# The projection's last tile is turned and convolved earlier, and the recurrence's first products wait for four constants

**Profiler page.** One profiled execution on the slowest core, in us unless ns is written; L12 is line 12 of the kernel. 1 busy time (PEld: TensorE's weight loads), 2 busy tenths in 40 slices (PEclk: granted clock), 3 DMA queues, 4 the chain that ended last, 5 costly groups with the idle time before them and its releaser, 6 DMA issues. The chain is left out here.

```text
span 6243.4 us, 153672 instructions
## 1 busy us (share of the span) xinstructions
PE 5548.6 (89%) x66428; PEld 3421.0 (55%) x66428; DVE 3091.6 (50%) x7020; ACT 1888.7 (30%) x4296; POOL 804.5 (13%) x896
## 2 busy tenths in 40 slices
PE   5999996898798699997989999959898987999979
PEld 1444443888666455554434444448886654555544
DVE  0233333444475677775312333344445675777733
ACT  0111111333255544442111111123333553444411
POOL 0000000444240000000000000023342300000000
PEclk9999997999899899998999999979999998999999
DMA  7311112222311200002441111132222121000043
GB/s 245 111 53 51 50 50 70 88 77 82 99 41 40 66 12 12 13 13 87 148 144 49 50 50 50 47 91 90 77 73 78 56 62 29 13 14 12 11 151 114
DMA packets 336940, 416.38 MB, mean 67 GB/s; under 512 B 103958, under 2 KB 263958, under 8 KB 335246
## 3 DMA queue, kind: packets, MB, share of 16 engines
q1 hardware_dynamic: 317360, 332.27, 16.5%
q0 software_dynamic: 18864, 74.33, 3.6%
q10 hardware_dynamic: 48, 0.05, 0.0%
HBM read 263.23 MB, written 143.33 MB: 65 GB/s over the span
## 5 line engine op out<-in xcount | busy, mean ns | idle before, releaser
L585 PE MATMUL a_ps_p<-a_w,a_hT 128*128 128x512 f32 (+1 forms) x3808 | 1604.5, 582 | 0.6 <-DVE a_hT L439 0.6
L585 PEld LDWEIGHTS a_ps_p<-a_w,a_hT 128*128 128x128 f32 x3808 | 720.6, 190 | 846.7 <-issue 819.5
L2238 PE MATMUL t_ps_s<-l_kT_all,t_qT 96*32 96x288 f32 x12288 | 884.8, 413 | 15.0 <-DMA t_qT<-mla_q 15.0
L2180 DVE CUSTOM_DVE_ANT_0 t_raw<-t_ps_s,t_zero 128x576 f32<-128x576 f32 x768 | 566.4, 737 | 320.7 <-PE t_ps_s L2238 307.7
L2158 ACT ACTIVATE t_raw<-t_raw,t_top 128x576 f32<-128x576 f32 x768 | 586.0, 764 | 16.8 <-issue 1.4
L2196 DVE STREAM_TRANSPOSE t_probsT<-t_raw 128x576 f32<-128x576 f32 x768 | 587.8, 766 | 0.1
L397 ACT ACTIVATE a_proj<-a_ps_p 128x512 f32<-128x512 f32 (+1 forms) x238 | 139.4, 586 | 1320.0 <-PE a_ps_p L585 1313.5
L2238 PEld LDWEIGHTS t_ps_s<-l_kT_all,t_qT 96*32 96x32 f32 x12288 | 334.2, 109 | 284.4 <-issue 50.6
L2536 PE MATMUL e_ps_y<-e_w,e_mT 128*128 128x512 f32 x1088 | 477.6, 597 | 13.1 <-DMA e_w<-w_out 13.1
L2264 PE MATMUL t_ps_o<-t_probsT,l_v_all 128*64 128x128 f32 x6912 | 418.9, 275 | 77.7 <-DVE t_out L2206 77.7
L2264 PEld LDWEIGHTS t_ps_o<-t_probsT,l_v_all 128*64 128x64 f32 x6912 | 376.2, 137 | 167.4 <-DVE t_probsT L2196 122.8
(11 more groups left out here) (299 smaller groups left out, 8175.3 us busy)
## 6 DMA issues: line engine op xcount, KB each, us to landing
s_feat<-conv_rwkv SPq DMA_DIRECT2D x68, 704.0 KB, 5.1
m_w<-w_mod SPq DMA_DIRECT2D x12, 2048.0 KB, 8.0
a_w<-w_in SPq DMA_DIRECT2D x12, 2048.0 KB, 18.6
conv_rwkv<-a_cv SPq DMA_DIRECT2D x34, 640.0 KB, 2.9
feat_attn<-a_fT SPq DMA_DIRECT2D x34, 576.0 KB, 3.4
a_x<-stream SPq DMA_DIRECT2D x34, 512.0 KB, 3.8
e_x<-stream POOLq DMA_DIRECT2D x34, 512.0 KB, 6.2
e_mix<-mix_tok SPq DMA_DIRECT2D x34, 512.0 KB, 5.6
```

Source lines behind the costliest of these rows:

```text
L585: mm = nc.tensor.matmul(ps_p[c % 4][:, 0:hi - lo], hT[:, k, :], w[:, k, lo:hi], start=(k == 0), stop=(k == KD - 1))
L2180: nc.vector.tensor_tensor_reduce(raw[:, u % N_RAW, j, :, :], ps_s[:, n % SLOTS, :, 0:HALF * W], zero[:, :, :], -1.0, 3.0e38, ALU.add, ALU. ...
L2238: mm = nc.tensor.matmul(ps_s[rows, n % SLOTS, a, 0:HALF * W], qT[:, t % 2, 2 * hp + e, j * W:(j + 1) * W], kT[:, a * HALF:(a + 1) * HALF, ...
```

**Starting point.**

| | before |
|---|---|
| median of 3 runs | 6272.78 us (6262.04 to 6273.84) |
| profiled execution | 6244.82 us, span 6243.4 us |
| PE busy | 5548.6 us (89%) |
| DVE busy | 3091.6 us (50%) |
| ACT busy | 1888.7 us (30%) |
| POOL busy | 804.5 us (13%) |
| granted TensorE clock, mean | 0.96 |

**Task.**

```python
def split_proj(x, cond, l, P):
    mod = jax.nn.silu(cond) @ P['w_mod'][l] + P['b_mod'][l]
    shift, scale, gate = jnp.split(mod, 3, -1)
    h = rms_norm(x, P['norm_w'][l]) * (1 + scale) + shift
    return jnp.split(h @ P['w_in'][l], SPLIT_POINTS, -1), gate
...
    r, k, v = jnp.split(centred_conv(jnp.concatenate([r, k, v], -1), P['rwkv_conv'][l]), 3, -1)
...
def rwkv_mixer(r, k, v, wd, ad, g, s0, l, P):
...
    w_log = -jax.nn.softplus(-(P['rwkv_w0'][l] + jnp.einsum('btl,dlc->btdc', jnp.tanh(wd), P['rwkv_w_up'][l]))) - 0.5
    decay = jnp.exp(-jnp.exp(w_log.astype(f32)))
    a = jax.nn.sigmoid(P['rwkv_a0'][l] + jnp.einsum('btl,dlc->btdc', ad, P['rwkv_a_up'][l]))
    kk = heads((k * P['rwkv_k_k'][l]).astype(f32), N_RWKV)
    kk = kk / jnp.maximum(jnp.sqrt(jnp.sum(kk * kk, -1, keepdims=True)), 1e-12)
...
    s_fin, ys = lax.scan(rwkv_step, s0.astype(f32), seq)
```

**Modification.** In the projection, groups 0 and 1 of the last tile's turning stand on TensorE between its chunk 3 and chunk 4, and their copies and edges come on VectorE right behind the convolution of tile 14. The key sum of tile 14 stands behind chunk 4, and the convolution and finish of tile 15 ahead of the norms of the last tile. In the recurrence the constants have three counters: `early_in` (the two low-rank weights, the parameters, the reset mask), `const_in` (four more) and `lev_in` (the 16 level masks). The first products wait for the first counter alone. VectorE makes the biases and the cumulative sum of the first tile ahead of the identities and the masks.

```diff
@@ -340,8 +340,8 @@
                                        (COL["krope"], COL["gm"], d["krope_tok"][t * P:(t + 1) * P, :])):
                         sp.dma_start(to, proj[:, t % 2, lo:hi]).then_inc(tok_out[t % 2], 16)
                 store_conv(NT - 3)
+                store_conv(NT - 2)
                 store_features(NT - 1)
-                store_conv(NT - 2)
                 store_conv(NT - 1)
                 for p in range(2):
                     n = (NT + 1 - p) // 2
@@ -411,10 +411,11 @@
                         act.drain()
                     for c in range(4, N_CHUNK):
                         evacuate(t, c)
+                        if t == NT - 1 and c == 4:
+                            kk_roots(NT - 3)
                     act.drain()
-                kk_roots(NT - 3)
+                kk_roots(NT - 2)
                 norm_roots(NT - 1)
-                kk_roots(NT - 2)
                 kk_roots(NT - 1)
 
             @block.vector
@@ -438,6 +439,13 @@
                             dve.wait_ge(xT_done, t * 2 + (k // 4 + 1))
                         nc.vector.tensor_scalar(hT[:, k, :], ps_x[k // 4][:, k % 4, :], mod[:, g, 1, k:k + 1],
                                                 mod[:, g, 0, k:k + 1], ALU.mult, ALU.add).then_inc(hT_done, 1)
+
+                def copy_recurrent(t):
+                    own = cT[:, t % 2, :, :]
+                    dve.wait_ge(turn_done, t * ng + 1)
+                    nc.vector.tensor_copy(own[:, 0:4, 1:P + 1], ps_t[0][:, :, :]).then_inc(fT_done, 1)
+                    dve.wait_ge(turn_done, t * ng + 2)
+                    nc.vector.tensor_copy(own[:, 4:6, 1:P + 1], ps_t[1][:, 0:2, :]).then_inc(fT_done, 1)
 
                 def norm_and_turn(t):
                     pj = proj[:, t % 2, :]
@@ -462,11 +470,8 @@
 
                         dve.wait_ge(feat_out[t % 2], (t // 2) * each_feat)
                     copy = nc.vector.tensor_copy
-                    own = cT[:, t % 2, :, :]
-                    dve.wait_ge(turn_done, t * ng + 1)
-                    copy(own[:, 0:4, 1:P + 1], ps_t[0][:, :, :]).then_inc(fT_done, 1)
-                    dve.wait_ge(turn_done, t * ng + 2)
-                    copy(own[:, 4:6, 1:P + 1], ps_t[1][:, 0:2, :]).then_inc(fT_done, 1)
+                    if t < NT - 1:
+                        copy_recurrent(t)
                     dve.wait_ge(turn_done, t * ng + 3)
                     copy(lora[:, t % 2, :], ps_t[0][:, 0, :])
                     copy(fT[:, t % 2, 0:3, :], ps_t[0][:, 1:4, :]).then_inc(fT_done, 1)
@@ -544,11 +549,12 @@
                         convolve(t - 2)
                     if t < NT - 1:
                         normalise_x(t + 1)
+                copy_recurrent(NT - 1)
+                edges_of(NT - 1)
                 finish_kk(NT - 3)
-                norm_and_turn(NT - 1)
-                edges_of(NT - 1)
                 convolve(NT - 2)
                 finish_kk(NT - 2)
+                norm_and_turn(NT - 1)
                 convolve(NT - 1)
                 finish_kk(NT - 1)
 
@@ -567,7 +573,7 @@
                 def kk_sums(t):
 
                     pe.wait_ge(ksq_done, t + 1)
-                    pe.wait_ge(fT_done, min(t + 2, NT) * ng)
+                    pe.wait_ge(fT_done, NT * ng if t == NT - 1 else (t + 2) * ng if t < NT - 3 else (NT - 1) * ng + 2)
                     if t > 0:
                         pe.wait_ge(kroot_done, t)
                     nc.tensor.matmul(ps_t[1][:, 0:2, :], head_ones[:, :], ksq[:, :], start=True, stop=True).then_inc(ksum_done, 1)
@@ -586,14 +592,23 @@
                                               start=(k == 0), stop=(k == KD - 1))
                     mm.then_inc(mm_done, 1)
 
-                def turn_out(t):
-                    pe.wait_ge(norm_done, t + 1)
+                def turn_out(t, which=range(ng)):
+
+                    if which[-1] > 1:
+                        pe.wait_ge(norm_done, t + 1)
                     for g, blocks in enumerate(groups):
+                        if g not in which:
+                            continue
+                        if g == 0:
+                            pe.wait_ge(proj_done, t * N_CHUNK + 2)
+                        if g == 3 and t == NT - 1:
+
+                            pe.wait_ge(kroot_done, t)
                         if g == 0 and t > 0:
 
                             pe.wait_ge(fT_done, t * ng)
                         if g == 1 and t > 1:
-                            pe.wait_ge(kroot_done, t - 1)
+                            pe.wait_ge(kroot_done, t - 1 if t < NT - 1 else t - 2)
                         if g > 1:
                             pe.wait_ge(fT_done, t * ng + (g - 1))
                         for i, blk in enumerate(blocks):
@@ -610,11 +625,14 @@
                         project(t, c)
                     if t > 0:
                         turn_out(t - 1)
+                    if t == NT - 1:
+                        turn_out(t, range(2))
                     for c in range(4, N_CHUNK):
                         project(t, c)
-                kk_sums(NT - 3)
-                turn_out(NT - 1)
+                        if t == NT - 1 and c == 4:
+                            kk_sums(NT - 3)
                 kk_sums(NT - 2)
+                turn_out(NT - 1, range(2, ng))
                 kk_sums(NT - 1)
 
 
@@ -687,14 +705,14 @@
             if name not in sems:
                 sems[name] = core.sem(f"s_{name}")
             return sems[name]
-        for name in ("const_in", "state_in", "state_sent", "masks_made", "wide_made", "zeroed",
+        for name in ("early_in", "const_in", "lev_in", "state_in", "state_sent", "masks_made", "wide_made", "zeroed",
...
             S(name)
-        n_const = 8 + 16
+        n_early, n_const = 4, 4
         steps = range(NT)
 
         def rows_of(s):
@@ -712,22 +730,25 @@
                         sp.wait_ge(S("rk_ready"), s - 1)
                     for i, row in enumerate(rows_of(s)):
                         sp.dma_start(feat[s % 2][:, i, :, :], d["conv_rwkv"][row:row + P, :, :]).then_inc(S(f"feat{s % 2}_in"), 16)
+                def load_levels(z):
+                    t = slice(C * z, C * z + C)
+                    for i in range(2):
+                        for h in range(2):
+                            sp.dma_start(lev_t[t, :, 2 * i + h, :], d["wide_masks"][t, W_LEV:W_LEV + N_LEV, 1 - i, t]).then_inc(S("lev_in"), 16)
+                            sp.dma_start(lev_0[t, 2 * i + h, :], d["wide_masks"][t, W_LEV, i, t]).then_inc(S("lev_in"), 16)
+
                 load(0)
-                sp.dma_start(par[:, :], d["rwkv_par"][bass.ds(l * P, P), :]).then_inc(S("const_in"), 16)
                 for i, name in enumerate(("w_up", "a_up")):
-                    sp.dma_start(up[C * i:C * i + C, :, :], d[name][bass.ds(l * C, C), :, :]).then_inc(S("const_in"), 16)
-                sp.dma_start(reset[:, :], d["reset"]).then_inc(S("const_in"), 16)
+                    sp.dma_start(up[C * i:C * i + C, :, :], d[name][bass.ds(l * C, C), :, :]).then_inc(S("early_in"), 16)
+                sp.dma_start(par[:, :], d["rwkv_par"][bass.ds(l * P, P), :]).then_inc(S("early_in"), 16)
+                sp.dma_start(reset[:, :], d["reset"]).then_inc(S("early_in"), 16)
                 sp.dma_start(ident[:, :], d["ident"]).then_inc(S("const_in"), 16)
                 sp.dma_start(masks[:, :, :, :], d["masks"]).then_inc(S("const_in"), 16)
                 sp.dma_start(head_sel[:, :], d["head_sel"]).then_inc(S("const_in"), 16)
                 sp.dma_start(half_sel[:, :, :], d["half_sel"]).then_inc(S("const_in"), 16)
 
                 for z in range(2):
-                    t = slice(C * z, C * z + C)
-                    for i in range(2):
-                        for h in range(2):
-                            sp.dma_start(lev_t[t, :, 2 * i + h, :], d["wide_masks"][t, W_LEV:W_LEV + N_LEV, 1 - i, t]).then_inc(S("const_in"), 16)
-                            sp.dma_start(lev_0[t, 2 * i + h, :], d["wide_masks"][t, W_LEV, i, t]).then_inc(S("const_in"), 16)
+                    load_levels(z)
                 load(1)
 
                 def halves(s):
@@ -970,16 +991,18 @@
 
                 flat = lambda t: t.rearrange("p h c -> p (h c)")
                 both = lambda t: flat(t).unsqueeze(1).broadcast_to([P, 2, 4 * C])
+                dve.wait_ge(S("early_in"), 16 * n_early)
+                nc.vector.tensor_scalar(kap[:, 0, :], par[:, 20:22], -1.0, None, ALU.mult)
+                nc.vector.tensor_scalar(kap[:, 1, :], par[:, 20:22], -1.0, 1.0, ALU.mult, ALU.add).then_inc(S("masks_made"), 1)
+                add_biases(0)
+                cumulate(0)
                 dve.wait_ge(S("const_in"), 16 * n_const)
+                nc.vector.tensor_copy(wide[:, :, :, :].rearrange("p w e n -> p (w e) n"),
+                                      flat(masks[:, M_EYE, :, :]).unsqueeze(1).broadcast_to([P, 14, 4 * C]))
+                dve.wait_ge(S("lev_in"), 16 * 16)
```

(9 more changed lines are left out.)

**Forecast.** Chains of short steps, with TensorE idle, were taken to set the time at the projection's end and recurrence's start. About 10.4 plus 9 us make 19.4 us a layer, 39 us for two: 6234 us, range 6219 to 6252 us.

**After the run.** Change in run time: -0.56%.

The kernel after takes 6233.34 us (median of 4 runs, 6227.45 to 6241.79), before 6269.52 us (4 runs of the same comparison): 36.2 us less, ratio 0.9944 with a 95% interval of 0.9929 to 0.9959. From its first instruction to that of the next stage, the projection took 925.3 us before in both layers, and 914.5 and 914.4 us after. The recurrence took 618.5 and 615.0 us before, 614.9 and 615.2 us after. These are some 25 us less in sum, and the stages that the change does not touch were 13 us longer in the trace of after. So this pair of traces does not show the 36.2 us as a whole.

What follows compares the result with a forecast made beforehand.

Steps and rivals of the forecast that it cites:

- A unit of 10.45 us and about 2 us of turning leave the projection's tail: Projection's tail: one convolution with norm (10.45 us) and two turning groups (1.97 us) leave, about 2 us return; net 10.4 us.
- The first products of the recurrence start about 8.9 us after it begins: Recurrence's start: four constants land about 2 us behind the features; products at about 1073.5 us, biases 10.7 us earlier.
- The identities and the masks slow GpSimd's chain by 1 to 2 us: Recurrence's start: identity copy and mask products run beside GpSimd's chain and may slow it 1 to 2 us; net 9 us.
- Nothing later has slack that would swallow the earlier start: Rest of projection and recurrence: no later slack swallows a start moved forward, so 19.4 us a layer counts in full.
- The granted clock as the way to slower: In one 156 us slice TensorE's granted clock falls from 0.9 to 0.7, costing up to 45 us; slower chance 0.02.

**Why the prediction held in its total, and which term of it did not.**

Main cause of the measured 36.2 us: two chains in which TensorE has almost nothing to do became shorter, in each of two layers. The tail of the projection went from 35.97 us to 23.15 us. One convolution with its key norm and two turning groups left it; the convolution went under the last products. With only the projection changed the kernel took 6229.71 us against 6251.46 us before, 21.75 us less; the projection's stage was 10.8 us shorter in both layers of the traces, 21.6 us in all. The start of the recurrence, from its first work to the first masked copy, went from 37.99 us to 30.90 us. With only the recurrence changed the kernel took 6232.68 us, 18.8 us less. The whole change measured 33.1 us on that chip and 36.2 us in the first comparison; the projection's 10.8 us and the start's 7.1 us, twice, are 35.8 us. The two halves alone add up to 40.5 us, 7.4 us more than the whole on that chip. That is inside the noise: the interval of the whole reaches from 25.6 to 41.3 us, and each half's is 8 us to either side.

The recurrence as a whole gained less in the traces than its start did: 618.1 us in the mean of four stretches with the old order, 612.9 us in six with the new, 5.2 us a layer. With the projection's 10.8 us that makes 32.0 us for two layers. Each half moves several steps at once; how much each step gave was read from the traces, not run by itself.

Point by point:

- **A unit of 10.45 us and about 2 us of turning leave the projection's tail, about 2 us come back between the products, net 10.4 us.** Right: 12.82 us left the tail, and 10.8 us are the net gain. In the trace of after, the last eviction came 3.61 us later, and the turning of tile 15, ahead of all that the change touches, already came 1.74 us later; so what was put between the products cost 1.87 us. In it are 0.61 us in which the moved turning waited for VectorE's last copy of the tile before.
- **The first products of the recurrence start about 8.9 us after it begins, the biases 10.7 us earlier than they did.** Right: 8.93 us, and 10.96 us earlier. The last of the four constants released them, not the 16 level masks. These came in time too, as forecast: VectorE's products of them followed its copy without idle time.
- **The identities and the masks slow GpSimd's chain by 1 to 2 us, net 9 us.** This is the term that was mis-sized. The mechanism was named, the cost was 3.8 us: GpSimd's two scalings took 4.86 us in place of 1.09 us, so 7.1 us were left of 10.95 us. The rows read as waiting, not as sharing. VectorE's copy took 1.0 us more, about as long as GpSimd's multiplication still ran beside it. Then the first scaling took 4.15 us in place of 0.55 us and ended 0.26 us behind VectorE's longest mask product. With the copy of the identities moved to ScalarE, and VectorE idle at that time, the scalings took 1.09 us again; the mask product came later there and held up a later GpSimd instruction (2.23 us in place of 0.72 us). The Trainium skill, in "SBUF — State Buffer" under "Who interferes with whom", has VectorE and GpSimd share one pair of SBUF ports. A VectorE copy in a 2-port mode contends for it, and so does a VectorE instruction with two inputs in SBUF when GpSimd reads SBUF; the pair is locked, so that whoever issues first has it for the whole instruction and the other blocks. ScalarE has ports of its own. The trace agrees: VectorE's copy waited about 1.0 us while GpSimd's multiplication was running, GpSimd's first scaling then stood for 3.6 us behind the copy and the mask products (each of which has two inputs in SBUF), and ScalarE's copy of 3.17 us left the scalings at 1.09 us. Corrected by this row alone, the forecast's 39 us become about 35 us.
- **Nothing later has slack that would swallow the earlier start.** Not contradicted: with only the recurrence changed the kernel gained 18.8 us (11.9 to 27.5 us by its interval), and its start 7.7 us in each layer. From the first masked copy on, the recurrence took 580.9 us in the mean of six stretches with the new order and 578.6 us in four with the old, inside a scatter of 576.9 to 584.9 us for one kernel. A loss of some 2 us in each layer could hide there.
- **The granted clock as the way to slower.** It did not come: the seventh slice of the page, where the first projection ends and the recurrence begins, went from 0.7 to 0.8 of full speed. The profile's windows over most of the low stretch, at the end of the projection and the start of the recurrence, before and after:

```profile
1039.00:1064.00 25.00, 2.44 (x4) 1.00 (x4) 16.84 (x26) 0.77 (x2) 0.00 (x0) 0.50 0.22 79
1064.00:1103.00 39.00, 3.69 (x76) 3.39 (x80) 7.33 (x11) 5.97 (x10) 11.88 (x13) 0.50 0.48 125
```

```profile
1042.00:1055.00 13.00, 1.22 (x2) 0.50 (x2) 7.12 (x10) 0.39 (x1) 0.00 (x0) 0.50 0.28 94
1055.00:1087.00 32.00, 3.97 (x80) 3.61 (x80) 8.93 (x11) 5.98 (x10) 16.05 (x13) 0.50 0.59 152
```

TensorE was busy for 2.44 of 25 us and 3.69 of 39 us there, and had the lower level, 1.2 GHz, all the time. The whole stretch at that level, in the first layer, was 81.9 us long before the change and 61.4 us after it. The dense stretch behind it, whose first microseconds are still at that level, ran at a mean clock of 0.89 before (1103 to 1136 us) and 0.90 after (1087 to 1127 us).

The range of 6219 to 6252 us held 6233.34 us. Two of the forecast's terms were right by the trace; the third, the slowing of GpSimd's chain, was put about 2 us too low in a layer. That 6234 us and 6233.34 us lie 0.7 us apart is luck. The forecast took 39 us, and 36.2 us were measured; it also took them from the median of three runs known then, 6272.78 us, and the kernel before had 6269.52 us in the comparison. The two errors cancel. A scatter of several us in the recurrence alone also means that the total's closeness says little of the terms.

**What to carry to other kernels.**

Where one stage drains and the next one fills, look for a chain of short steps on engines that the steady part of the kernel hides, and ask of each step on it whether its inputs exist before the last products: a step that can go under them leaves the tail whole (10.45 us here), and a wait for all constants can be cut to those that the first products read (the products began 8.7 us earlier here; with VectorE's fill and mask products put behind the biases, these came 10.96 us earlier). Work that is moved out of the head of a chain still lands beside something: when it is VectorE's copies or products of two tiles, reckon with one of the two engines standing still for most of the overlap, not for a small part of it (GpSimd lost 3.8 us and VectorE's copy 1.0 us here), and look whether ScalarE is idle there. With the copy on ScalarE the chain was 2.0 us shorter.

**What was not expected of the hardware.**

VectorE and GpSimd cost each other most of the overlap: 4.86 us for two GpSimd scalings that take 1.09 us alone, and a VectorE mask product of 2.81 us that takes 1.75 us alone. In the dense part of the recurrence, the stretch with the same 16,128 weight loads took 575.4 to 584.9 us in the ten stretches with the identities on VectorE, and 570.6 and 576.4 us in the two with them on ScalarE. The mean granted clock was 0.96 in the longest and 0.98 in the shortest, but also 0.98 in one of 583.0 us. A shift of 2 us in a layer can't be read from one pair of traces there.
